# A two-part model: 39 blocks in the second expert layer, another order in the combination, a norm in two operations

## What was changed

The number of blocks becomes a tuple, 40 for the first expert layer and 39 for the second, and every place that used 40 takes it by layer. In the stage enter, modulation group 4 of layer 1 is computed before the first transposes and in another bank, group 5 at the very end, group 3 is picked later, and the gate row is made after the third tile's combination. In the last norm, the pass that subtracts the mean and multiplies by the inverse root goes into the two passes that multiply by the gain and add the shift.

```diff
+BLOCKS = tuple(NE + (2 * tokens - 2) // P for tokens in (SEQ + META, SEQ))
...
-    for j in range(NBLK + 2):
-        if j < NBLK:
+    for j in range(BLOCKS[L] + 2):
+        if j < BLOCKS[L]:
             pe.wait_ge(*k.after("moe x lo", L, j))
...
 def enter_tensor(k, pe):
     ada_rows(k, pe, 1, 3, 3)
     gate_tensor(k, pe, 0)
+    ada_rows(k, pe, 1, 4, 2)
     spread_tensor(k, pe, 0, 0)
-    pe.wait_ge(*k.after("ada picked", 1, 3))
-    ada_rows(k, pe, 1, 4, 3)
     spread_tensor(k, pe, 0, 1)
     pe.wait_ge(*k.after("gate row", 0))
-    ada_rows(k, pe, 1, 5, 7)
+    pe.wait_ge(*k.after("ada picked", 1, 4))
     spread_tensor(k, pe, 0, 2)
-    pe.wait_ge(*k.after("ada picked", 1, 4))
-    pe.wait_ge(*k.after("ada picked", 1, 5))
+    pe.wait_ge(*k.after("ada picked", 1, 3))
     spread_tensor(k, pe, 0, 3)
+    pe.wait_ge(*k.after("u hi", 0, 0, 0))
+    ada_rows(k, pe, 1, 5, 4)
...
     combined(0)
     combined(1)
     unit(0)
+    ada_pick(k, dve, 1, 4, 2)
+    unit(1)
+    combined(2)
+    spread_vector(k, dve, 0, 0, k.UTE)
+    gate_row(k, dve, 0)
+    unit(2)
+    combined(3)
+    spread_vector(k, dve, 0, 1, k.UTE)
     ada_pick(k, dve, 1, 3, 3)
-    gate_row(k, dve, 0)
-    combined(2)
-    unit(1)
-    ada_pick(k, dve, 1, 4, 3)
-    spread_vector(k, dve, 0, 0, k.UTE)
-    combined(3)
-    unit(2)
-    ada_pick(k, dve, 1, 5, 7)
-    spread_vector(k, dve, 0, 1, k.UTE)
     unit(3)
-    ada_done(k, dve, 1)
     split_low(k, dve, k.FIRST[("even_in",)])
     spread_vector(k, dve, 0, 2, k.UTE)
     split_low(k, dve, k.FIRST[("even_in",)] + 1)
     spread_vector(k, dve, 0, 3, k.UTE)
+    ada_pick(k, dve, 1, 5, 4)
+    ada_done(k, dve, 1)
...
     def scale(t):
         dve.wait_ge(*k.after("ln root", s, t))
+        if s == 3:
+            dve.reciprocal(k.RS[:, t:t + 1], k.RT[:, t:t + 1]).then_inc(*V.step("unit rows", s + 1, t))
+            return
...
-        dve.tensor_tensor(k.H[:, t, :], k.H[:, t, :], row(k, f"lng{s}"), ALU.mult).then_inc(*V.step())
+        dve.scalar_tensor_tensor(out=k.H[:, t, :], in0=k.H[:, t, :], scalar=k.MV[:, t, 0:1], in1=row(k, f"lng{s}"),
+                                 op0=ALU.subtract, op1=ALU.mult).then_inc(*V.step())
         dve.wait_ge(*V.now())
-        dve.tensor_tensor(k.H[:, t, :], k.H[:, t, :], row(k, f"lnb{s}"), ALU.add).then_inc(*V.step("final rows", t))
+        dve.scalar_tensor_tensor(out=k.H[:, t, :], in0=k.H[:, t, :], scalar=k.RS[:, t:t + 1], in1=row(k, f"lnb{s}"),
+                                 op0=ALU.mult, op1=ALU.add).then_inc(*V.step("final rows", t))
...
+    if s == 3:
+        whole(XT - 2)
     scale(XT - 1)
...
     def gates(m):
         pe.wait_ge(*k.after("rg"))
+        if m == 0:
+            pe.wait_ge(*k.after("ada picked", 1, 5))
```

More of the change, by code:

```diff
@@ L171, in load_list @@
     follow[k.FIRST[("attout",)] + 3] = [(2, n) for n in range(ADA_PARTS)] + late[14:18]
-    follow[k.MOE0[1] + 3 * NBLK - 1] = late[18:24]
+    follow[k.MOE0[1] + 3 * BLOCKS[1] - 1] = late[18:24]
     for n in range(ADA_PARTS):
@@ L202, in place_chunks @@
             w_age.update({SPLIT_SLOTS + i: n - 1 + (i + 1) / 8 for i in range(MOE_SPLIT_EXTRA)})
-        moe = any(c in range(b, b + 3 * NBLK) for b in k.MOE0)
+        moe = any(c in range(b, b + 3 * n) for b, n in zip(k.MOE0, BLOCKS))
         r = min((s for s in raw_age if moe or s < RAW_SLOTS), key=lambda s: raw_age[s])
@@ L215, in load_chunk @@
     prev = k.RAW_PREV[c]
-    L = next((i for i, b in enumerate(k.MOE0) if c in range(b, b + 3 * NBLK)), None)
+    L = next((i for i, b in enumerate(k.MOE0) if c in range(b, b + 3 * BLOCKS[i])), None)
     if prev is not None:
@@ L812, with moe_chunk @@
 XG_SLOTS = 4
-MOE_ORDER = [(b, part) for j in range(NBLK + 2) for b, part in ((j, 0), (j - 2, 2), (j, 1)) if 0 <= b < NBLK]
-def moe_chunk(c0, j, part):
-    return c0 + MOE_ORDER.index((j, part))
+MOE_ORDER = [[(b, part) for j in range(n + 2) for b, part in ((j, 0), (j - 2, 2), (j, 1)) if 0 <= b < n] for n in BLOCKS]
+def moe_chunk(L, c0, j, part):
+    return c0 + MOE_ORDER[L].index((j, part))
 def moe_tensor(k, pe, L, c0):
@@ L831, in gate_up @@
     def gate_up(j, part):
-        c = moe_chunk(c0, j, part)
+        c = moe_chunk(L, c0, j, part)
         wh, wl = chunk_pair(k, pe, c)
@@ L851, in down @@
             pe.wait_ge(*k.after("moe y", L, j - 1))
-        c = moe_chunk(c0, j, 2)
+        c = moe_chunk(L, c0, j, 2)
         wh, wl = chunk_pair(k, pe, c)
@@ L869, in moe_tensor @@
             down(j - 2)
-        if 1 <= j <= NBLK:
+        if 1 <= j <= BLOCKS[L]:
             turn_hidden(j - 1)
-        if j + 1 < NBLK:
+        if j + 1 < BLOCKS[L]:
             turn_rows(j + 1)
-        if j < NBLK:
+        if j < BLOCKS[L]:
             gate_up(j, 1)
@@ L909, in moe_scalar, with moe_due @@
     x_high(0)
-    for j in range(NBLK + 2):
-        if 1 <= j <= NBLK:
+    for j in range(BLOCKS[L] + 2):
+        if 1 <= j <= BLOCKS[L]:
             silu(j - 1)
-        split_high(k, act, moe_due(c0, j, 0))
-        split_high(k, act, moe_due(c0, j, 1))
+        split_high(k, act, moe_due(L, c0, j, 0))
+        split_high(k, act, moe_due(L, c0, j, 1))
         if j >= 2:
             rows_out(j - 2)
-        if 1 <= j <= NBLK:
+        if 1 <= j <= BLOCKS[L]:
             hidden_high(j - 1)
-        if j + 1 < NBLK:
+        if j + 1 < BLOCKS[L]:
             x_high(j + 1)
-        split_high(k, act, moe_due(c0, j, 2))
-def moe_due(c0, j, n):
+        split_high(k, act, moe_due(L, c0, j, 2))
+def moe_due(L, c0, j, n):
     b, part = ((j, 0), (j - 2, 2), (j, 1))[n]
-    if 0 <= b < NBLK:
-        return min(moe_chunk(c0, b, part) + MOE_LOOK, c0 + 3 * NBLK - 1)
+    if 0 <= b < BLOCKS[L]:
+        return min(moe_chunk(L, c0, b, part) + MOE_LOOK, c0 + 3 * BLOCKS[L] - 1)
     return 0
@@ L959, in moe_vector @@
     x_low(0)
-    for j in range(NBLK + 2):
-        if 1 <= j <= NBLK:
+    for j in range(BLOCKS[L] + 2):
+        if 1 <= j <= BLOCKS[L]:
             hidden(j - 1)
-        split_low(k, dve, moe_due(c0, j, 0))
-        split_low(k, dve, moe_due(c0, j, 1))
-        if 1 <= j <= NBLK:
+        split_low(k, dve, moe_due(L, c0, j, 0))
+        split_low(k, dve, moe_due(L, c0, j, 1))
+        if 1 <= j <= BLOCKS[L]:
             hidden_low(j - 1)
-        if j + 1 < NBLK:
+        if j + 1 < BLOCKS[L]:
             x_low(j + 1)
-        split_low(k, dve, moe_due(c0, j, 2))
+        split_low(k, dve, moe_due(L, c0, j, 2))
 def moe_gpsimd(k, pool, L, c0):
@@ L981, in scatter @@
             *k.counter(f"scattered{j % 2}").step("scattered", L, j, by=16))
-    for j in range(NBLK):
-        if j + XG_SLOTS < NBLK:
+    for j in range(BLOCKS[L]):
+        if j + XG_SLOTS < BLOCKS[L]:
             gather(j + XG_SLOTS)
@@ L987, in moe_gpsimd @@
             scatter(j - 2)
-    scatter(NBLK - 2)
-    scatter(NBLK - 1)
-    for j in (NBLK - 2, NBLK - 1):
+    scatter(BLOCKS[L] - 2)
+    scatter(BLOCKS[L] - 1)
+    for j in (BLOCKS[L] - 2, BLOCKS[L] - 1):
         pool.wait_ge(*k.after("scattered", L, j))
@@ L1982, in join_vector @@
         V.mark("row done", "lng3")
+        whole(XT - 1)
+        return
     for t in range(XT - 2, XT):
[L1984 to L1987, removed]
+        spread_vector(k, dve, s + 1, t, ut)
 def join_scalar(k, act, s, ut):
@@ L3238, in chunk_list @@
             moe0.append(len(out))
-            for n, (b, part) in enumerate(MOE_ORDER):
+            for n, (b, part) in enumerate(MOE_ORDER[st[1]]):
                 src = dram["moe"][3 * (NE * st[1] + b) + part] if b < NE else None
```

## What the kernel has to compute

```python
def hierarchical_moe(h, ...):   # 32 experts, 2 per token: first_block, layers 0 and 1
    ...
    return (jax.nn.silu(xb @ w_gate[e]) * (xb @ w_up[e])) @ w_down[e]   # per block of one expert's rows
...
    return rmsnorm(h, final_norm)[:, N_META:]

def ada_mod(c, w, b):
    m = (jax.nn.silu(c) @ w + b)[:, None, :]
    shift, scale, gate = jnp.split(m, 3, axis=-1)
    return shift, scale, 1.0 + gate

def layer_norm(x, g, b):
    ...
    return ((xf - mu) * lax.rsqrt(var + LN_EPS) * g + b).astype(x.dtype)

def second_block(x, c, ...):
    for layer in range(DEPTH):
        shift, scale, gate = ada_mod(c, ada_w[layer, 0], ada_b[layer, 0])
        u = x * (1.0 + scale) + shift
        y = even_mixer(u, ...) if layer % 2 == 0 else fox_attention(u, ...)
        x = layer_norm(ALPHA * x + gate * y, ln_g[layer, 0], ln_b[layer, 0])
        shift, scale, gate = ada_mod(c, ada_w[layer, 1], ada_b[layer, 1])
        u = x * (1.0 + scale) + shift
        y = jnp.square(jax.nn.relu(u @ mlp_w1[layer] + mlp_b1[layer])) @ mlp_w2[layer] + mlp_b2[layer]
        x = layer_norm(ALPHA * x + gate * y, ln_g[layer, 1], ln_b[layer, 1])
    return x
```

## Where the time went without the edit

| | |
|---|---|
| median of 3 runs | 2750.19 us (2748.05 to 2752.6) |
| the profiled execution | 2748.15 us, span 2746.4 us |
| PE busy | 2486.0 us (91%) |
| DVE busy | 1855.2 us (68%) |
| ACT busy | 1352.5 us (49%) |
| chain that ended last | PE 74%, DVE 17%, ACT 4%, DMA 3%, issue 2% |
| 1200 to 1243 us (end of the second expert layer) | PE busy 41.80 of 43 us, granted clock 1.00 |
| 1243 to 1300 us (enter and start of the mixer) | PE busy 38.55 of 57 us, granted clock 0.82 |

### Its profile

How to read it: one execution, slowest core, us unless ns; L and a number is a source line. 1 busy time by engine, 2 the same in 40 slices (tenths; PEclk the granted TensorE clock), 3 DMA queues, 4 the chain that set the end, 5 groups by cost and what they waited for, 6 DMA issues and landing times.

```text
span 2746.4 us, 31023 instructions
## 1 busy us (share of the span) xinstructions
PE 2486.0 (91%) x11522; PEld 2000.7 (73%) x11522; DVE 1855.2 (68%) x2261; ACT 1352.5 (49%) x1815; POOL 211.0 (8%) x218
## 2 busy tenths in 40 slices
PE   6699999798896999997987899999897889899997
PEld 5488888587674888884665688887665767788886
DVE  5599999655675999985873755456883864744346
ACT  4288888445423888885531333223422653423321
POOL 1122222100001222211000000000000000000000
PEclk9799999899897999998996999999998999999998
DMA  5499980621075999625220244332210003223220
GB/s 203 178 377 369 364 332 25 226 101 47 9 270 229 365 367 360 236 65 217 74 72 16 85 153 155 121 138 92 78 62 16 1 34 128 77 103 112 92 85 31
DMA packets 100084, 416.45 MB, mean 152 GB/s; under 512 B 25816, under 2 KB 26176, under 8 KB 60624
## 3 DMA queue, kind: packets, MB, share of 16 engines
q1 hardware_dynamic: 71024, 373.27, 37.3%
q0 software_dynamic: 28912, 41.20, 4.2%
HBM read 482.79 MB, written 48.76 MB: 194 GB/s over the span
## 4 chain that ended last, share of the span: by engine, by line
PE 74%; DVE 17%; ACT 4%; DMA 3%; issue 2%; SPq 0%; POOL 0%; DVEq 0%; ACTq 0%; POOLq 0%
PE psum L107 21%; PE psum L108 21%; PE psum L109 21%; PE psum L828 3%; DVE w_low L278 2%; PE psum L1674 2%; ACT w_high L256 1%; DMA raw<-in_ada 1%; DVE w_low L1018 1%; DVE rg_in L2339 1%; DVE ada_sums L1709 1%; DVE gla_head L2339 1%; DVE residual_tmp L1938 1%; PE psum L845 1%; DVE bn L1946 1%
## 5 line engine op out<-in xcount | busy, mean ns | idle before, releaser
L278 DVE TENSOR_TENSOR w_low<-raw,w_high 128x2048 fp32r<-128x2048 f32 (+1 forms) x212 | 477.6, 2262 | 274.5 <-ACT w_high L256 254.3
L256 ACT ACTIVATE w_high<-raw 128x2048 fp32r<-128x2048 f32 (+1 forms) x212 | 399.8, 1891 | 357.3 <-PE psum L109 296.1
L107 PE MATMUL psum<-x_high,w_high 128*128 128x512 f32 x848 | 348.4, 411 | 21.7 <-DVE x_low L1018 9.4
L108 PE MATMUL psum<-x_high,w_low 128*128 128x512 f32 x848 | 340.1, 401 | 0.0
L109 PE MATMUL psum<-x_low,w_high 128*128 128x512 f32 x848 | 338.1, 399 | 0.0
L107 PEld LDWEIGHTS psum<-x_high,w_high 128*128 128x128 f32 x848 | 161.1, 190 | 69.5 <-ACT u_tile L1804 6.9
L107 PE MATMUL psum<-w_high,xg_high 128*128 128x512 f32 x480 | 195.2, 407 | 6.2 <-DVE xg_low L939 6.2
L107 PE MATMUL psum<-w_high,mlp_high 128*128 128x512 f32 x512 | 199.6, 390 | 1.2 <-DVE mlp_low L1018 1.2
L108 PE MATMUL psum<-w_high,mlp_low 128*128 128x512 f32 x512 | 199.3, 389 | 0.0
L109 PE MATMUL psum<-w_low,mlp_high 128*128 128x512 f32 x512 | 199.2, 389 | 0.0
L108 PEld LDWEIGHTS psum<-x_high,w_low 128*128 128x128 f32 x848 | 160.7, 190 | 43.6 <-issue 5.9
(11 more groups left out here) (560 smaller groups left out, 5327.3 us busy)
## 6 DMA issues: line engine op xcount, KB each, us to landing
raw<-in_moe SPq DMA_DIRECT2D x138, 1024.0 KB
raw_extra<-in_moe SPq DMA_DIRECT2D x102, 1024.0 KB
raw<-in_mlp SPq DMA_DIRECT2D x64, 1024.0 KB
raw<-in_ada SPq DMA_DIRECT2D x48, 1024.0 KB
raw<-in_evin SPq DMA_DIRECT2D x10, 1024.0 KB
rows<-in_rows POOLq DMA_DIRECT2D x18, 512.0 KB, 4.5
raw<-in_foxqk SPq DMA_DIRECT2D x8, 1024.0 KB
xn_rows<-xn_tiles POOLq DMA_DIRECT2D x9, 512.0 KB, 2.9
```

The costliest lines, as they stand in the source:

```text
L107: pe.matmul(out, ah, bh, start=first, stop=False)
L108: pe.matmul(out, al, bh, start=False, stop=False)
L256: act.activation(wh[:, 0:w], raw[:, 0:w], ACT.Copy).then_inc(*k.A.step("high", c))
L278: dve.tensor_tensor(wl[:, 0:w], k.RAW[k.RAW_AT[c]][:, 0:w], wh[:, 0:w].bitcast(F32), ALU.subtract).then_inc(*k.V.step("low", c))
```

## Expected

It took TensorE to bound the second expert layer, an alternation of short steps the path after it, and VectorE the tail. Savings of 9.3 + 4 + 3.3 = 16.6 us took 2750.2 to 2733.6 us; predicted 2733.5 us, range 2727 to 2739.

## Measured

Change in run time: -0.35%.

Over 20 executions each, the changed kernel has a median of 2750.43 us (2735.12 to 2752.04) and the kernel before 2754.22 us (2747.89 to 2766.51). The ratio is 0.9965 with a 95% interval of 0.9951 to 0.9979: faster by 0.35%, or 9.6 us of 2754.22 us, where 16.6 us were forecast; the two medians alone are 3.8 us apart. The profiled execution took 2751.92 us, with a span of 2750.1 us and a mean granted clock of 0.940; before, the span was 2746.4 us at 0.945.

The account below looks back on a forecast made before the run.

Parts of the forecast that it names:

- the forecast's sum: Whole kernel: 9.3 + 4 + 3.3 = 16.6 us saved, from 2750.2 to 2733.6 us.
- One block less: Second expert layer: TensorE works without gaps, so dropping the fortieth block takes 9.3 us straight off the path.
- The new order: Stage enter: VectorE no longer idles for the gate row, last u tile 4 to 5 us earlier; 4 us net.
- The setback that it named: Stage enter: two 1 MB loads now beside the expert rows may hold up the gate row by 2 to 3 us.
- a tie with the last tile: Stage enter: TensorE finishes the last modulation group (7 us) nearly when the last u tile is ready, capping the gain.
- The last norm: Tail, VectorE the chain: each tile's 0.81 us scale pass goes, other passes keep 1.22 and 1.23 us; four tiles save 3.3 us.

## Afterwards

### Why the prediction was wrong

The main cause is the clock granted to TensorE in a stage that the change leaves as it was. With that clock alike, the change is worth about 12 to 16 us of the 16.6 us forecast: with 16 extra matmuls that keep TensorE's clock up ahead of the routing of layer 1 in both kernels (granted clock 1.00 in the first turns), the changed one took 2736.05 us and the one before 2751.88 us, 15.8 us apart; without them, the changed kernel's executions at the higher mean clock (a lower group of times) had a median of 2740.01 us in the first sitting against 2751.67 us, and of 2736.06 us against 2748.84 us in a later one. What made it 9.6 us by the ratio of 0.9965 in the first sitting is the mix: 13 of the changed kernel's 20 executions, and 5 of the 20 of the kernel before, fell into an upper group (medians 2751.62 and 2765.32 us). Both traces of the changed kernel from the upper group show where its time goes: in the routing of layer 1, ahead of everything the change touches, the router's products for the last two tiles take 6.88 us and not 3.66 us, and from the first turn (a transpose on TensorE) to the end of the next modulation group 30.36 and 30.48 us and not the 19.69 us of the kernel before, with the granted clock of the stretch at 0.64 and not 0.88. Run again, the unedited changed kernel had 2 of 7 executions in the upper group and a ratio of 0.9953, not 0.9965.

The step that failed is thus one that the prediction did not have: it took the 2750.2 us of three executions as the one time of the kernel before and subtracted from it, without a term or a width for the clock in the unchanged stages. Three executions from 2748.05 to 2752.6 us all lay in the lower group, so nothing in them showed the upper one, some 11 to 14 us above. Of the 16.8 us between the 2733.6 us of the forecast's sum and the median of 2750.43 us, 10.4 us are the step from the changed kernel's lower group (2740.01 us) to that median. The other 6.4 us are a change worth 11.7 us between the lower groups and not 16.6 us, and a kernel before that stood 1.5 us higher in the first sitting (2751.67 and not 2750.19 us). The range of 2727 to 2739 us holds the lower group of the later sitting (2736.06 us); the lower group of the first is 1.0 us above it.

What decides the group is shown only in part. In the two traces with the low clock in the routing, TensorE had waited 7.16 and 6.91 us for the first normed tile; in the four traces without it and without extra matmuls (one of the kernel before, three of kernels with parts or a variant of the change), 5.83 to 6.13 us. But the clock fell in all six: the first 16 turns behind the wait took 3.67 or 3.68 us, and 1.91 us where the extra matmuls filled the wait. What differs is when it came back: in the four, ahead of the first router products, which take 1.87 us for 16; in the two, only behind all router products, at about 826 and 825 us, inside the modulation group, though TensorE was busy from the first turn on. The Trainium skill (TensorE: Matmul & The Clock Gate, Part 1: The HAM clock gate) says that the array's clock is cut to 1.2 GHz when it has been idle, and that the window over which its activity is watched "doesn't reset when your kernel starts", so that the point of the change of clock differs between executions. The first half agrees with the granted clock of 0.50 behind the wait; the second no run here can show by itself, though the same instructions met either clock. What kept the clock down for so long in the two traces stays open. So does why 13 of the first 20 executions of the changed kernel were in the upper group, against 5 of 20 of the kernel before: chance in the sitting, or an effect of the change on the clock ahead of it. Over all sittings it is 15 of 27 against 10 of 57, so the second is not excluded.

Point by point:

- One block less, 9.3 us: right. With the 39 blocks alone the lower group fell by 9.2 us (2740.69 against 2749.88 us), and between the first and the last scatter the changed kernel's trace is 8.77 us shorter (9.31 us for the block, against some 0.01 to 0.02 us more on most of the others).
- The new order, 4 us: too high. In the changed kernel's trace the stretch from the last scatter to the mixer's first product fell by 1.7 us; with the order alone the lower group fell by 3.4 us and the trace by 0.6 us from the issue of the expert rows on. The prediction took it that VectorE would no longer idle for the gate row; it still waited 2.64 us for it (4.72 us before). The setback that it named, a gate row held up by 2 to 3 us, was about as large as it said: the gate row took 20.12 us in the chain and not 17.02 us. That the earlier 1 MB loads are the reason is argued, not shown: they were issued from 1259.21 us on, while the gate row was on its way, and in the kernel before only from 1263.95 us on, when it had come, but no run moved them alone. With the gate row loaded first, the wait was gone and the stretch from the first combination to the mixer was 2.4 us shorter, but the expert rows came 3.5 us later. Two sizes were wrong. The last tile was ready 42.18 us behind the last scatter and not 44.83 us, 2.7 us earlier and not 4 to 5 us. And the last modulation group, put at 7 us and at a tie with the last tile, began at the lower clock (0.50 up to 1286 us, 1.00 from 1288 us on), took 8.39 us in the chain, and held TensorE up to the mixer's first product at 1291.85 us, where the part of the last tile that this product needs had been ready at 1290.75 us (1290.06 and 0.69 us). That is 1.1 us more.
- The last norm, 3.3 us: half. From the start of TensorE's last matmul to VectorE's last result it is 12.42 us and not 14.17 us, so 1.75 us (read from the two traces; the norm alone was not run). The prediction took VectorE for the chain through the whole tail. That held before; with the scale passes gone, VectorE waits for TensorE's rows six times and not three (11.5 us in all, against 10.1 us), and the first tiles' savings end there. The two passes also take 1.28 us each and not 1.22 and 1.23 us. The Trainium skill (VectorE: DVE Perf Modes, the section on the perf-mode tier table) puts a float32 operation with one tensor and scalars in a tier twice as quick as one with two tensors. The traces agree in direction: 0.81 us for the old scale pass, 1.22 us for a multiplication of two tensors of that size. The scalar form with two tensors takes 1.28 us here, so folding the scale into the passes cost 0.05 to 0.06 us each.
- The sum: 9.2, 0.6 to 3.4 and 1.75 us are 11.6 to 14.4 us of the 16.6 us forecast; the runs with the extra matmuls gave 15.8 us, those without 11.7 and 12.8 us between the lower groups.

### What to carry to other kernels

Before a gain of half a per cent is forecast or judged, look at how the executions of the unchanged kernel spread, and compare the executions, or the stretches of the traces, that have the same granted clock: here a stage ahead of the change weighed 10.7 us, nearly as much as the change. When an engine is the chain only because another's results come a little faster than it takes them, a saving on it ends where it catches up: read the waits of the first tiles and of the last ones apart. A load moved earlier runs beside other transfers, and one of those may come later: here the gate row took 20.12 us and not 17.02 us with two loads of 1 MB beside it.

### What the runs showed of the hardware that was not expected

The same instruction stream, up to the second expert layer, ran with two courses of TensorE's clock: in the routing of layer 1 a granted clock of 0.88 or of 0.64 over the same matmuls (169 and 170 in the rows), 10.67 us apart to the end of the modulation group. In both the clock had fallen to 0.50 in TensorE's wait ahead; in one it was back at 1.00 within 4 us of work, in the other only after some 25 us in which TensorE was busy without a gap with turns, router products of 36 columns and the start of the modulation group. Sixteen matmuls of 128x512 in an idle stretch ahead cost the kernel before about 2 us in the lower group (2751.88 against 2749.88 us), and none of its 11 executions was in the upper group.
